# Cached attention of a decoder step: keys turned in 32x32 blocks on VectorE, float32 products in four column tiles

**Profiler page.** How to read it: one execution, slowest core, us unless ns; L and a number is a source line. 1 busy time by engine, 2 the same in 40 slices (tenths; PEclk the granted TensorE clock), 3 DMA queues, 4 the chain that set the end, 5 groups by cost and what they waited for, 6 DMA issues and landing times.

```text
span 1782.2 us, 21928 instructions
## 1 busy us (share of the span) xinstructions
PE 1493.8 (84%) x6889; PEld 687.5 (39%) x6889; DVE 624.6 (35%) x1247; ACT 369.5 (21%) x707; POOL 88.3 (5%) x154
## 2 busy tenths in 40 slices
PE   3989756688888798899998999999998999999870
PEld 2537534566676463433332222222232222222220
DVE  1366786688788622511111111111111111111104
ACT  1104223477677501100000000000000000000001
POOL 0000001011001000000000000000000000000003
PEclk7999876789889899799999999999999999999995
DMA  9220024377876823499999999999999999999974
GB/s 387 73 95 1 0 82 154 113 248 247 254 239 197 330 83 115 191 384 419 417 419 417 420 416 419 417 419 419 417 420 416 419 416 420 418 419 418 416 325 138
DMA packets 128560, 535.59 MB, mean 301 GB/s; under 512 B 20625, under 2 KB 21362, under 8 KB 92658
## 3 DMA queue, kind: packets, MB, share of 16 engines
q1 hardware_dynamic: 106914, 493.00, 69.8%
q0 software_dynamic: 10896, 35.27, 5.6%
q10 hardware_dynamic: 10720, 6.95, 1.3%
HBM read 519.30 MB, written 15.88 MB: 300 GB/s over the span
## 4 chain that ended last, share of the span: by engine, by line
SPq 41%; PE 32%; DVE 13%; issue 6%; DMA 4%; ACT 2%; ACTq 0%; DVEq 0%; POOLq 0%; POOL 0%
PE psum L887 27%; SPq L487 23%; SPq L485 18%; PE psum L890 5%; DMA ring<-in_w_in 2%; DMA ring<-in_w_down 2%; DVE keys_low L1585 1%; DVE values_low L1589 1%; DVE ring L1596 1%; DVE ring L1471 1%; DVE arena L1847 1%; DVE ring L1472 1%; DMA ring<-expert_rows,rowi 0%; ACTq L640 0%; DVE ring L1449 0%
## 5 line engine op out<-in xcount | busy, mean ns | idle before, releaser
L887 PE MATMUL psum<-ring,arena 128*64 128x512 f32 (+3 forms) x3472 | 861.3, 597 | 83.0 <-DMA ring<-in_w_down 49.0
L887 PEld LDWEIGHTS psum<-ring,arena 128*64 128x64 f32 (+2 forms) x3472 | 263.3, 140 | 641.2 <-issue 397.0
L887 PE MATMUL psum<-arena 128*64 128x512 f32 (+5 forms) x972 | 242.3, 578 | 45.2 <-ACT ring L608 30.2
L1789 DVE TENSOR_SCALAR arena<-psum 128x512 f32<-128x512 f32 x33 | 22.8, 692 | 392.1 <-PE psum L887 392.1
L887 PEld LDWEIGHTS psum<-arena 128*64 128x64 f32 (+2 forms) x972 | 93.8, 162 | 170.1 <-issue 115.4
L887 PE MATMUL psum<-arena,ring 128*128 128x288 f32 x480 | 128.0, 429 | 14.6 <-DMA ring<-in_w_in 9.0
L770 ACT ACTIVATE arena<-psum 128x512 f32<-128x512 f32 x34 | 20.4, 599 | 515.9 <-PE psum L887 515.9
L890 PE MATMUL psum<-cst,ring 128*128 128x128 f32 (+1 forms) x640 | 93.3, 296 | 35.2 <-DVE keys_low L1585 21.5
L887 PEld LDWEIGHTS psum<-arena,ring 128*128 128x128 f32 x480 | 95.8, 202 | 45.6 <-DMA ring<-in_w_in 13.0
L1804 DVE COPY arena<-psum 128x512 f32<-128x512 f32 x33 | 22.8, 692 | 241.7 <-PE psum L887 241.7
L890 PE MATMUL psum<-cst,arena 128*128 128x128 f32 (+2 forms) x455 | 67.4, 285 | 40.2 <-DVE arena L1326 15.3
(11 more groups left out here) (249 smaller groups left out, 935.8 us busy)
## 6 DMA issues: line engine op xcount, KB each, us to landing
ring<-in_w_gate_up SPq DMA_DIRECT2D x264, 1024.0 KB, 20.9
ring<-in_w_down SPq DMA_DIRECT2D x132, 1024.0 KB, 25.2
ring<-in_cache_k SPq DMA_DIRECT2D x128, 256.0 KB, 3.0
ring<-in_cache_v POOLq DMA_DIRECT2D x64, 256.0 KB, 4.2
ring<-in_cache_v SPq DMA_DIRECT2D x64, 256.0 KB, 3.0
expert_rows<-arena POOLq DMA_DIRECT2D x66, 128.0 KB, 5.5
ring<-in_w_in SPq DMA_DIRECT2D x8, 1024.0 KB, 23.5
ring<-in_w_gate SPq DMA_DIRECT2D x8, 1024.0 KB, 21.4
```

The lines of the kernel that those rows point to most:

```text
L887: return nc.tensor.matmul(out, lhsT=a, rhs=b, start=start, stop=stop, skip_group_check=True)
L1789: TS(gg, gate_half, LIMIT, None, ALU.min).then_inc(e_g, 1)
```

**Old kernel.**

- time, median of 3: 1790.78 us (1787.35 to 1791.5)
- profiled execution: 1784.04 us, span 1782.2 us
- TensorE matmul, weight load: 1493.8 us (84%), 687.5 us (39%)
- VectorE, ScalarE, GpSimd: 624.6, 369.5, 88.3 us
- TensorE clock granted, mean: 0.930
- moved by DMA: 535.59 MB

**Task.**

```python
def diff_attend(q, q_pos, k_segs, v_segs, kpos_segs, lam):
    scale = HEAD_DIM ** -0.5
    scores = []
    for k, kp in zip(k_segs, kpos_segs):
        s = jnp.einsum('bqhcd,bkhcd->bhcqk', q, k, preferred_element_type=jnp.float32) * scale
        causal = kp[None, :] <= q_pos[:, None]
        scores.append(jnp.where(causal[None, None, None], s, NEG_INF))
    p = jax.nn.softmax(jnp.concatenate(scores, axis=-1), axis=-1)
    w = p[:, :, 0] - lam * p[:, :, 1]
    ...
        outs.append(jnp.einsum('bhqk,bkhe->bqhe', w[..., off:off + n].astype(v.dtype), v,
                               preferred_element_type=jnp.float32))
    ...
# in the layer: past keys and values (8 samples x 2048 positions), then the samples' own
o = diff_attend(q, pos, [past_k, k], [past_v, v], [past_pos, pos], lam)
o = rms_norm(o.astype(x.dtype), lp['attn_subln_g']) * (1.0 - lambda_init)
```

**Change tried.** The key turn goes to VectorE: one instruction per slot transposes its 32x32 blocks, 128 x 2048 float32, from slots 0 to 3 into slots 8 to 11, and the key slot is free at once. A block holds 32 positions on one side and 32 of the dimensions on the other, and so queries are placed, with zeros around them, so that four products of 32 rows each (one per quarter of a head's 128 dimensions, with the four heads in four column tiles of TensorE) sum up the scores of a quarter of the positions in each of four row groups. Products are float32, with no split in high and low parts. The scores of a sample are one bank of 128 x 512; the maximum over the four row groups goes through two small block transposes. The product with a pattern matrix scaled by 1 / denominator and by 1 or -lambda gives p0 - lambda p1 before the value product; the weights are turned on VectorE and the value product takes 16 pages in four column tiles; a last small product puts a sample's rows into a tile for all samples. Samples are no longer interleaved on TensorE: scores, weights, values and placing of a sample follow each other, and VectorE turns the next sample's keys between its steps. SyncE loads keys alone and GpSimd all values. The weights of the following stages go to other slots, and the order of the slots for expert weights is a list.

```diff
--- before.py
+++ after.py
...
+RING += [(f"K{s}", s, 4, NB) for s in range(4)] + [(f"V{s}", 4 + s, 0, NB) for s in range(4)]
+RING += [(f"KT{s}", 8 + s, 0, 1) for s in range(4)]
+RING += [("w_glu", 0, 1, 1), ("w_bs0", 1, 1, 1), ("w_bs1", 2, 1, 1), ("w_ba0", 3, 1, 1), ("w_ba1", 8, 1, 1)]
+RING += [(f"w_out{k}", (9, 10, 11, 4)[k], 1, 1) for k in range(4)]
...
-FIRST_SLOT = 5
+CHUNK_SLOTS = (5, 6, 7, 0, 1, 2, 3, 8, 9, 10, 11, 4)
...
+        KT = ring[:, 8:12, :].rearrange("p s (g c i) -> p (s g) c i", g=4, c=16)
+        QT = at(6912, H, 4, NB, NS)
+        knT = at(7424, 16, NSMP)
+        Qs = at(I0, NB, H, 4, 32)
+        E = at(I0 + 4096, 544)
+        wT = at(I0 + 4640, NPG, 32)
+        wTn = at(I0 + 5152, 32)
...
             pages_of(sp, "K", ck, 0)
+            with sp.Fori(1, NB) as b:
+                pages_of(sp, "K", ck, b)
             load("w_glu", A["ssm_w_glu"][0].rearrange("(k p) n -> p k n", p=P),
                  slot("w_glu").rearrange("p (k n) -> p k n", k=4))
-            load("w_bs0", A["w_branch_ssm"][0, 0:256, :].rearrange("(k p) n -> p k n", p=P),
-                 slot("w_bs0").rearrange("p (k n) -> p k n", k=2))
-            sp.wait_ge(s_s5, 1)
-            with sp.Fori(0, NB - 1) as b:
-                pages_of(sp, "K", ck, b + 1, (0, 1, 2))
-                pages_of(sp, "V", cv, b, V_BY_SP)
-                pages_of(sp, "K", ck, b + 1, (3,))
-            pages_of(sp, "V", cv, NB - 1, V_BY_SP)
-            sp.wait_ge(s_eT, NB)
-            load("w_bs1", A["w_branch_ssm"][0, 256:512, :].rearrange("(k p) n -> p k n", p=P),
...
+            def sample_exps(b):
+                act.wait_ge(k_nbias, b + 1)
+                nc.scalar.activation(E[:, 512:544], snw, ACT.Exp, scale=SCALE, bias=nbias[:, 0:1], accum_out=es[:, 1:2])
+                nc.scalar.activation(E[:, 0:512], psum[:, 0, :], ACT.Exp, scale=SCALE, bias=nbias[:, 0:1],
+                                     accum_out=es[:, 0:1]).then_inc(k_exp, 1)
+            def sample_pv_copy(b):
+                act.wait_ge(k_pv, b + 1)
+                if b:
+                    act.wait_ge(k_ot, b)
+                nc.scalar.activation(Osb, psum[:, 2, :], ACT.Copy).then_inc(k_o, 1)
+            for b in range(NB):
+                sample_exps(b)
+                sample_pv_copy(b)
+            head_rms(2, P, 1)
...
-                pages_of(pool, "V", cv, j, V_BY_POOL)
+                pages_of(pool, "V", cv, j)
...
-            def keys_turn(i, pg):
-                if pg % 4 == 0:
-                    pe.wait_ge(loaded[SLOT[f"K{pg // 4}"]], loaded_at(f"K{pg // 4}", i))
-                if not (isinstance(i, int) and pg < 2):
-                    pe.wait_ge(p_keyl, i * NPG + (pg - 1))
+            S, W, O, M = (psum[:, i, :] for i in range(4))
+            def queries_copy():
+                pe.wait_ge(s_kvtok, 1)
+                for a in range(KVQ):
+                    last = mm(M[32 * a:32 * a + 32, :], ident[0:NSMP, 0:NSMP], qk[0:NSMP, 0, 2, :], True, True)
+                last.then_inc(k_rep, 1)
+            def sample_scores(b):
+                for s in range(4):
+                    pe.wait_ge(freed[SLOT[f"K{s}"]], free_at(f"K{s}", b + 1))
+                if b:
+                    pe.wait_ge(k_acc, b)
+                for e in range(4):
+                    for h in range(H):
+                        mm(S[32 * h:32 * h + 32, :], Qs[:, b, h, e, :], KT[:, :, 4 * h + e, :], e == 0, e == 3)
+                for e in range(4):
+                    for h in range(H):
+                        last = mm(M[32 * h:32 * h + 32, 0:NSMP], Qs[:, b, h, e, :], knT[:, 4 * h + e, :], e == 0, e == 3)
+                        if b == NB - 1 and e == 3 and h == H - 1:
+                            last.then_inc(k_scored, 1)
+                if b < NB - 1:
+                    last.then_inc(k_scored, 1)
+            def sample_weights(b):
+                pe.wait_ge(k_etot, b + 1)
                 for h in range(H):
-                    last = tr(psum[:, pg % 2, h * P:(h + 1) * P], ring[:, SLOT[f"K{pg // 4}"], (pg % 4) * 512 + h * P:(pg % 4) * 512 + (h + 1) * P])
-                last.then_inc(p_turned, 1)
...
-            def scores(i, g):
-                b = g // 2
-                if g == 0:
-                    pe.wait_ge(s_qb, i + 1)
-                if g % 2 == 0 and not isinstance(i, int):
-                    pe.wait_ge(s_sum, i * 5 + (b - 4))
-                pe.wait_ge(p_keyl, i * NPG + (2 * g + 2))
+                    last = mm(M[32 * h:32 * h + 32, 32:33], C("sameq")[:, 32 * h:32 * h + 32], etot, True, True)
+                last.then_inc(k_den, 1)
+                pe.wait_ge(k_dg, b + 1)
+                for a in range(KVQ):
+                    mm(W[32 * a:32 * a + 32, :], Dg[:, a, :], E[:, 0:512], True, True)
+                mm(M[0:32, 64:96], Dg[:, 0, :], E[:, 512:544], True, True).then_inc(k_w, 1)
+            def sample_values(b):
+                pe.wait_ge(k_wt, b + 1)
+                if b:
+                    pe.wait_ge(k_o, b)
+                for pg in range(NPG):
+                    s, g = pg // 4, pg % 4
+                    if g == 0:
+                        pe.wait_ge(s_vpool[s], 64 * (b + 1))
+                    last = mm(O[32 * g:32 * g + 32, :], wT[:, pg, :], ring[:, SLOT[f"V{s}"], g * 512:(g + 1) * 512],
+                              s == 0, s == 3 and g > 0)
+                    if g == 3:
+                        last.then_inc(freed[SLOT[f"V{s}"]], 1)
+                mm(O[0:32, :], wTn, vt[:, 2, :], False, True).then_inc(k_pv, 1)
+            def sample_place(b):
+                pe.wait_ge(k_o, b + 1)
+                if b:
+                    pe.wait_ge(k_acc, b)
+                place = C("place").rearrange("p (h c) -> p h c", h=H)
                 for h in range(H):
-                    for p, part in enumerate((keyh, keyl)):
-                        last = mm(psum[0:64, 2 + b, (g % 2) * 256:(g % 2 + 1) * 256], query(h), part[:, g % 2, h, :],
-                                  h == 0 and p == 0, h == H - 1 and p == 1)
-                        if g % 2 == 1 and h == 0 and p == 0:
-                            last.then_inc(freed[SLOT[f"K{g // 2}"]], 1)
-                last.then_inc(s_group, 1)
...
-            def values(j, pg):
-                if pg == 0:
-                    pe.wait_ge(s_el, j + 1)
-                pe.wait_ge(p_vall, j * NPG + (pg + 1))
-                first = mm(psum[0:64, 7, :], e2[:, pg, :], valh[:, pg % 3, :], pg == 0, False)
-                if pg % 4 == 3:
-                    first.then_inc(freed[SLOT[f"V{pg // 4}"]], 1)
-                mm(psum[0:64, 7, :], e2[:, pg, :], vall[:, pg % 3, :], False, False).then_inc(p_used, 1)
...
+                    last = mm(M[32 * h:32 * h + 32, 128:256], place[:, h, 28 - NS * b:60 - NS * b], Osb[:, h * DV:(h + 1) * DV], True, True)
+                last.then_inc(k_ot, 1)
             pe.wait_ge(s_pvr, 2)
             pe.wait_ge(act_done, ACT_JOB["glu"])
...
+            queries_copy()
+            pe.wait_ge(k_prep, 1)
+            for b in range(NB):
+                sample_scores(b)
+                sample_weights(b)
+                sample_values(b)
+                sample_place(b)
+            pe.wait_ge(k_acc, NB)
+            for s in range(4):
+                pe.sem_inc(freed[SLOT[f"KT{s}"]], 1)
...
-            def key_low(i, pg):
-                v.wait_ge(p_keyh, i * NPG + (pg + 1))
-                place = (slice(None), (pg // 2) % 2, slice(None), slice((pg % 2) * P, (pg % 2 + 1) * P))
-                TT(keyl[place], psum[:, pg % 2, :].rearrange("p (h c) -> p h c", h=H), keyh[place], ALU.subtract).then_inc(p_keyl, 1)
-            def value_low(j, pg):
-                v.wait_ge(p_valh, j * NPG + (pg + 1))
-                TT(vall[:, pg % 3, :], ring[:, SLOT[f"V{pg // 4}"], (pg % 4) * 512:(pg % 4 + 1) * 512], valh[:, pg % 3, :],
-                   ALU.subtract).then_inc(p_vall, 1)
...
+            S, W, O, M = (psum[:, i, :] for i in range(4))
+            def sample_prepare():
+                for c in (mcol, wTn):
+                    nc.vector.memset(c, 0.0)
+                nc.vector.memset(knT, 0.0)
+                step(nc.vector.memset(Qs, 0.0))
+                step(TT(sgn, sc[:, 11:12], C("second"), ALU.mult))
+                step(TT(sgn, sgn, C("first"), ALU.add))
+                nc.vector.transpose(knT[0:NSMP].rearrange("p c t -> p (c t)"), qk[0:NSMP, 1, 2, :])
+                v.wait_ge(k_rep, 1)
+                step(nc.vector.transpose(QT.rearrange("p h e b q -> p (h e b q)"), M))
+                for a in range(KVQ):
+                    rows_ = slice(32 * a, 32 * a + 32)
+                    for e in range(4):
+                        o = a * QC + e // 2 * NS
+                        ins = CP(Qs[rows_, :, :, e, o:o + NS], QT[rows_, :, e, :, :].rearrange("p h b q -> p b h q"))
+                ins.then_inc(k_prep, 1)
+            def turn_keys(b, s):
+                wait_loaded(v, f"K{s}", b)
+                if b:
```

(246 more changed lines are left out.)

100 lines of the change are left out of this document (16 added, 84 removed).

**Forecast.** The prediction took the loop over samples as the bound, with transfers setting the new period: 25.5 us saves 8.6 us in each of seven periods, 60 us, while query preparation and a shorter tail cancel, giving 1731 us, between 1702 and 1765 us.

**Effect.** Faster: a run takes 4.7% less time than it did.

The changed kernel takes 1704.18 us (median of 4, 1702.46 to 1705.88) against 1789.07 us: a ratio of 0.9525, interval 0.9507 to 0.9543, faster by 84.9 us. Forecast were 1731 us, 1702 to 1765.

A forecast was written before the change was run, and what follows sets the result against it.

The forecast's parts named there:

- The old period of 34.1 us: Loop over samples before the change: three engines waiting on each other set the 34.1 us between exponentials, not the transfers.
- The new series of steps: One sample in the changed loop: key turns, maximum, small steps, products, exponentials and copies in series take 20 to 23 us.
- 37 products of 512 columns: TensorE's products for a sample: about 4.3 us if four column tiles overlap, twice that if the clock falls.
- four key turns: VectorE's turns of a sample's keys, in series with the other steps: about 2.3 us each.
- The transfers: Changed loop over samples: loading 8.4 MB of cache pages binds, 24 to 27 us a sample, taken as 25.5 us.
- 308 GB/s: Lower transfer rate assumed for cache pages in the changed loop, 246 / 0.80; with 354 GB/s it gives 24 to 27 us.
- 354 GB/s: Upper transfer rate assumed for cache pages in the changed loop, 351 / 0.99.
- Preparing the queries: Added work before the loop, with the first key turns: some 15 us, cancelled by a shorter tail.
- the old tail: Stretch behind the last exponential, about 20 us before the change: becomes shorter, cancelling the cost of preparing queries and first turns.
- The experts' stage behind: Stage after the loop: bound by transfers at 418 GB/s, it moves forward whole.
- The way to the other side: Loop over samples: 37 products take 32 us, the period 44 us, the time 1865 us; slower overall had chance 0.05.

**Why the prediction was right in direction and too cautious in size.**

**Main cause.** The change gains 84.9 us because a sample of cached attention takes 22.9 us in place of 34.1 us, seven times 11.2 us. With the low products and their subtractions alone taken out of the kernel before, the period was 28.6 us and the time 1740.4 us: 49.5 us are what the old structure gives back without the low parts. The other 35 us come with the new structure: keys turned on VectorE with no copy out of PSUM, no rounding copies on ScalarE, and one short series of steps a sample (19.8 us where nothing waits for a transfer). Which of these gives how much was not taken apart. The new structure needs the new division of the loads: with half of the value pages given back to SyncE the changed kernel took 1729.1 us, 25 us more. In the old structure, without low parts, moving all value pages to GpSimd brought nothing (1738.9 against 1740.4 us).

**The old period of 34.1 us was said to be set by three engines that wait on each other, not by the transfers.** Right as far as it was tried: with work taken from VectorE and TensorE, and loads and queues as they were, it fell to 28.6 us.

**The new series of steps was forecast at 20 to 23 us.** It takes 19.8 us, the shortest periods, but the sum came out partly by luck: two of its terms were wrong and nearly cancel. It had 37 products of 512 columns at 4.3 us and four key turns at 9.2 us, one behind the other. Rows of a short period after (start, length):

```profile
442.79 2.31 DVE L1487 STREAM_TRANSPOSE ring<-ring 128x2048 f32<-128x2048 f32 x1
442.94 2.02 PE L814 MATMUL psum<-arena 128*32 128x512 f32 x10 [0.66 <-DVE arena L1505]
...
445.73 4.45 DVE L1487 STREAM_TRANSPOSE ring<-ring 128x2048 f32<-128x2048 f32 x2
445.85 5.12 PE L814 MATMUL psum<-ring,arena 128*32 128x512 f32 x32 [0.89 <-DVE arena L1512]
...
450.80 1.02 PE L814 MATMUL psum<-arena 128*32 128x512 f32 x2
...
453.43 3.64 PE L814 MATMUL psum<-ring,arena 128*32 128x512 f32 x32 [0.50 <-DVE arena L1520]
```

The 37 products took 11.8 us (2.02 + 5.12 + 1.02 + 3.64). The 41.36 us of 96 records in the profile before, read as 0.43 us for a product, counts two records for each float32 product: the code has 48 products there, 0.86 us each. The 25.90 us of 120 records, read as 0.22 us for a product in two column tiles, are 60 products in the same way, 0.43 us each. Four column tiles do overlap: the 16 score products are 32 records and took 3.64 us, 0.23 us a product. So 37 of them are about 8.4 us at that speed, and more in the part of the loop at the lower of the clock's two levels (the granted clock is 0.74 to 0.76 of full speed on the mean). The key turns, 2.27 us each as forecast, for the most part do not stand in the series: two run beside the value products (from 445.73 and 445.85 us) and one beside the products that weight the scores (442.79 and 442.94 us).

**The transfers were said to bind then, at 25.5 us a sample.** This is the step that failed, in size and partly in mechanism. One end of its range, 308 GB/s, came from dividing 246 GB/s by a busy share of 0.80, as if the share were a scale for the rate. It isn't: in stretches of the loop after, the rate grew faster than the share (first and last two columns: stretch in us, share, GB/s):

```profile
368.00:391.00 23.00, 14.98 (x124) 3.92 (x124) 10.43 (x14) 0.68 (x2) 9.88 (x18) 0.73 1.03 385
...
437.00:460.00 23.00, 13.14 (x160) 4.31 (x152) 14.68 (x27) 2.09 (x8) 6.56 (x12) 0.85 0.91 303
460.00:483.00 23.00, 14.27 (x76) 3.33 (x80) 10.01 (x10) 1.26 (x4) 9.90 (x19) 0.63 1.04 387
```

The other end, 354 GB/s, came from ten microseconds that were taken to load cache pages alone; in them ScalarE also issued stores and loads of 8 to 512 KB. With one slot of value pages issued by ScalarE the period was 21.5 us with the DMA engines full (387 GB/s); by that run's waits for keys this is as far as the transfers let it go, which no further run tested. The kernel as changed runs at 22.9 us because of a limit that the prediction didn't look at: GpSimd's issuing, 16 pages at 1.22 us, in turn with the series of steps. A sample's last product waits for its last page, and the next pages wait for that sample's products, since there is one set of value slots. Taking four of GpSimd's issues away gave 9.8 us with the same bytes. A second set of slots, with which GpSimd could run ahead, was not tried. The Trainium skill, DMA: Bandwidth & Descriptors, Rules for kernel authors, says that spreading loads over issuing engines doesn't help bandwidth and only saves issue time. Here issue time was what bound, and saving it gave those 9.8 us. The 2.6 us between 25.5 and 22.9, seven times, are 18 us of the 27 us that the forecast was off.

**Preparing the queries was to cost some 15 us and the old tail to become as much shorter.** Nearly, as a sum: the first exponential comes 3.0 us earlier, and the part behind the last one is 3.1 us shorter, together 6 us of gain where none was forecast.

**The experts' stage behind was to move forward whole.** Nearly: the loop ends 84.5 us earlier in the profiled executions, the span 79.5 us. (The medians differ by 84.9 us; the profiled execution before, 1784.04 us, is 5 us below its median.) The branch and output products ran 32.98 and 43.27 us against 31.29 and 41.57 us, at a mean granted clock of 0.95 and 0.97 (1.00 before); in the loop ahead of them TensorE was busy 31 of 50 us in place of 28.5 of 34. Rows of the chain of waits after (start, length, what):

```profile
539.89 32.98 PE psum L814 x128
575.09 43.27 PE psum L814 x96
```

**The way to the other side, column tiles that don't overlap and a clock that halves, 1865 us.** It did not happen: 16 products in four tiles took 3.64 us, and the clock stayed at 0.74 to 0.76 on average. Its own sum, seven periods longer by 9.9 us, is nearer 1860 us.

**What to carry to other kernels.**

When work between loads and products is taken out, count what is left per turn of the loop on each issuing queue (issues times the time of one), beside the bytes: here three times lay close together, the series of steps with 19.8 us, GpSimd's issuing with 19.6 us and the transfers with 21.5 us, and because steps and issuing wait for each other the period was 22.9 us, longer than each of them. A product's time is read from the number of products in the code, not from the number of records in the profile. A transfer rate is read from a stretch whose DMA engines are full, not scaled up from a partly busy one by its share. In a loop with long and short turns in alternation, look for two resources that take turns in waiting for each other.

**What the runs showed of the hardware.**

- Issuing one 256 KB page whose number is read from a table takes 1.18 us on SyncE with the reading of the number (16 in 18.86 us, from start to start) and 1.22 us on GpSimd.
- Loads into 64 of 128 rows kept the DMA engines busy 0.99 of the time at 264 GB/s, where loads into all rows had 0.99 at 360 GB/s over the same 150 us. Why was not tried.
- A float32 product of 512 columns and 128 rows took 0.86 us alone (48 in 41.36 us), 0.43 us in two column tiles (60 in 25.90 us) and 0.23 us in four (16 in 3.64 us). The profile shows two records for each.
- VectorE turns the 32x32 blocks of 128 x 2048 float32 in 2.27 us, 1.11 ns a column; a product of two tensors over 128 x 2304 took 2.56 us in the kernel before, as much per column.
